# The branch projection of a gated merge as three fp32r products of split operands, with all rounds of the merge written out

## The diff under test

The branch projection becomes three fp32r products too. GpSimd rounds each block of branch weights to a high part and subtracts it, beside the gate weights; ScalarE writes the rounded high part of each branch's rows (4 blocks of 128 x 576 for each branch) and VectorE the rest, in place of steps of their own in the order of the work ("split"). The high parts lie on memory that earlier stages have left. All four rounds are written out, so the loops of rounds 2 and 3 go; the transposes of the final states stay near the start of round 2, followed by the split of branch 0's rows four units on. Semaphores are merged, and the waits for the branches' rows are now for each block of split rows.

```diff
@@ -37,7 +37,7 @@
 LEVELS = (64, 32, 16, 8, 4, 2, 1)
 SLOT = 2048
 ITEMS = TP // P + NSEQ
-PEEL = 2
+PEEL = 4
 MOE_T = 24
 SPARE = MOE_T - NE
 RAW, HIS, LEAD = 10, 5, 4
...
@@ -239,7 +239,10 @@
         steps.append(("pool", "product", j))
         merge(1)
         steps.append(("pool", "out", j))
+        if j:
+            steps.append(("split", 2, j - 1))
     steps.append(("lru", "conv", 0))
+    steps.append(("split", 2, KW - 1))
     merge(1)
     steps += [("lru", "product", 0), ("lru", "sigmoids", 0)]
     for j in range(KW):
...
@@ -263,8 +266,13 @@
         steps.append(("sgu", "product", j))
         merge(1)
         steps.append(("sgu", "out", j))
+    merge(len(units) - 2 * 16 - 8)
+    steps += [("split", 1, j) for j in range(KW)]
+    merge(len(units) - 2 * 16)
+    steps.append(("states",))
+    merge(4)
+    steps += [("split", 0, j) for j in range(KW)]
     merge(len(units))
-    steps.append(("states",))
     return steps
 
 
...
@@ -401,6 +409,11 @@
         g_lo = [place(f"gate_weights_lo{b}", 2048 * b, [P, KD, P], F32R) for b in range(2)]
         g_hi = [place(f"gate_weights_hi{b}", 2048 * b + 1024, [P, KD, P], F32R) for b in range(2)]
         p_raw = [place(f"branch_weights{b}", 7168 - 1024 * b, [P, KW, P]) for b in range(2)]
+        p_lo = [place(f"branch_weights_lo{b}", 7168 - 1024 * b, [P, KW, P], F32R) for b in range(2)]
+        p_hi = [place(f"branch_weights_hi{k}", at, [P, KW, P], F32R) for k, at in enumerate((48192, 6656, 38400))]
+        ob_lo = place("branch_rows_lo", 16896, [P, 4, KW, T], F32R)
+        ob_hi = [place(f"branch_rows_hi{k}", at, [P, size, T], F32R) for k, (at, size) in
+                 enumerate(((21504, KW), (23808, KW), (36736, 2), (34432, KW), (38400, 2)))]
         ob = place("ob", 16896, [P, 4, KW, T])
         mer = place("mer", 26112, [P, KD, T])
         q_all = place("q_all", 26112, [P, KW, T])
...
@@ -544,6 +557,18 @@
         def plain_wait(eng, semaphore, value):
             eng.wait_ge(semaphore, value)
 
+        def p_hi_of(i, d):
+            return p_hi[1] if d % 2 else p_hi[0 if 8 * i + d < 17 else 2]
+
+        def ob_hi_of(branch, j):
+
+            if branch == 2:
+                return ob_hi[2 if j < 2 else 4][:, j % 2]
+            return ob_hi[branch][:, j]
+
+        def rows_before(branch, j):
+            return KW * (3 - branch) + j
+
         def tiles_used(eng):
 
             eng.wait_ge(rt_eid, 1)
...
@@ -951,13 +975,43 @@
                 act.activation(gate[:, b, :], bank[b][:, 0:HALF], ACT.Sigmoid,
                                bias=pc[:, bass.ds(col, 1)]).then_inc(free[b], 1)
 
+            def prefetch(i, d):
+                if d < NT:
+                    half = slice(None), slice(i * 512 - 1024, i * 512 - 512)
+                    act.dma_start(x_tok[0:TILES[d], d, :][half], x0_d[P * d:P * d + TILES[d], :][half]).then_inc(ld_x, 16)
+                else:
+                    slot = chunk[f"wo{d - NT + 1}"][0]
+                    half = slice(None), slice(i * KW - 2 * KW, i * KW - KW), slice(None)
+                    act.dma_start(slot_k8(slot)[half], w1024(w_out, d - NT + 1)[half]).then_inc(landed[slot], 16)
+
+            def round_rows(branch, j):
+
+                if branch == 3:
+                    act.wait_ge(hg_done, j + 1)
+                    if j == 0:
+                        act.wait_ge(hg_stored, 32 * KW)
+                        b, n = uses[f"OS{KW - 1}"]
+                        act.wait_ge(full[b], n + 1)
+                else:
+                    act.wait_ge(ob_done, rows_before(branch, j) - KW + 1)
+                if branch < 2 and j == 0:
+                    act.wait_ge(full[3], (1 - branch) * 8 + merge_base[3] + 8)
+                act.activation(ob_hi_of(branch, j), ob[:, branch, j], ACT.Copy).then_inc(ob_hi_done, 1)
+
             for step in taking_order(steps[2 * NT:], {"z": 2, "kv": 2, "merge": 1}):
-                if step[0] == "z":
+                if step[0] == "split":
+                    round_rows(step[1], step[2])
+                elif step[0] == "z":
                     z_out(step)
                 elif step[0] == "kv":
                     kv_out(step[1])
                 elif step[0] == "hgrn":
+                    if step == ("hgrn", "norm", KW - 1):
+                        for j in range(KW - 1):
+                            round_rows(3, j)
                     hgrn(step[1], step[2])
+                    if step == ("hgrn", "norm", KW - 1):
+                        round_rows(3, KW - 1)
                 elif step[0] == "lru":
                     lru(step[1], step[2])
                 elif step[0] == "merge":
...
@@ -965,6 +1019,8 @@
                         act.wait_ge(hg_done, KW)
                         act.wait_ge(rows_filled, 16)
                     merge_unit(plain_wait, step[1], step[2])
+                    if step[1] >= 2 and step[2] % 2:
+                        prefetch(step[1], step[2] // 2)
                 elif step[:2] == ("sgu", "norm") and step[2] < NT:
                     deviation(n_ln, TILES[step[2]])
                     n_ln += 1
...
@@ -1374,13 +1416,13 @@
                     for n, (w, x) in enumerate(pairs):
                         m = mm(bank[half][:, 0:HALF], w[d % 2][:, k, :], x[:, k, cols], k == 0 and n == 0, k == KD - 1 and n == 2)
                 m.then_inc(full[half], 1)
-                if isinstance(i, int) and (i, u) == (0, 0):
-                    pe.wait_ge(hg_done, KW)
-                wait(pe, p_landed[d % 2], i * 64 + 16 * (d // 2 + 1))
+                wait(pe, p_lo_done, i * 8 + (d + 1))
                 wait(pe, free[2 + half], i * 8 + (merge_base[2 + half] + u // 2))
                 for k in range(KW):
-                    rhs = ob[:, bass.ds(3 - i, 1), k, half * HALF:half * HALF + HALF].rearrange("p a n -> p (a n)")
-                    m = mm(bank[2 + half][:, 0:HALF], p_raw[d % 2][:, k, :], rhs, k == 0, k == KW - 1)
+                    if u == 0:
+                        pe.wait_ge(ob_lo_done, rows_before(3 - i, k) + 1)
+                    m = three(bank[2 + half][:, 0:HALF], p_hi_of(i, d)[:, k, :], p_lo[d % 2][:, k, :],
+                              ob_hi_of(3 - i, k)[:, cols], ob_lo[:, 3 - i, k, cols], k == 0, k == KW - 1)
                 m.then_inc(full[2 + half], 1)
 
             pe.wait_ge(ld_masks, 16)
...
@@ -1392,13 +1434,8 @@
                 elif step[0] == "hgrn":
                     hgrn(step[1], step[2])
                 elif step[0] == "merge":
-                    if step[2] == 0:
-                        if step[1]:
-                            for j in range(KW):
-                                released(f"pp{j}")
-                                released(f"ps{j}")
                     merge_unit(plain_wait, step[1], step[2])
-                elif step[0] != "states" and step[1] != "product":
+                elif step[0] == "split" or step[0] != "states" and step[1] != "product":
                     pass
                 elif step[0] == "pool":
                     j = step[2]
...
@@ -1434,11 +1471,6 @@
                         for j in range(KW):
                             m = pe.transpose(ps[0:rows, P * j:P * j + P], src(j), ident)
                         m.then_inc(fu, 1)
-
-            pe.wait_ge(sgu_done, KW)
-            with pe.Fori(PEEL, 4) as i:
-                for u in range(16):
-                    merge_unit(loop_wait, i, u)
 
             def token_major(name, x, w, t):
 
...
@@ -2089,9 +2124,21 @@
                 wait(dve, free[nb], i * 8 + (merge_base[nb] + u // 2 + 1))
                 dve.tensor_tensor(o, o, prod[:, half, :], ALU.add).then_inc(mer_add, 1)
 
+            def rest_of_rows(branch, j):
+                dve.wait_ge(ob_hi_done, rows_before(branch, j) + 1)
+                dve.tensor_tensor(ob_lo[:, branch, j], ob[:, branch, j], ob_hi_of(branch, j).bitcast(F32),
+                                  ALU.subtract).then_inc(ob_lo_done, 1)
+
             for step in taking_order(steps, {"merge": 1}):
                 if step[0] == "hgrn":
+                    if step == ("hgrn", "norm", KW - 1):
+                        for j in range(KW - 1):
+                            rest_of_rows(3, j)
                     hgrn(step[1], step[2])
+                    if step == ("hgrn", "norm", KW - 1):
+                        rest_of_rows(3, KW - 1)
+                elif step[0] == "split":
+                    rest_of_rows(step[1], step[2])
                 elif step[0] == "pool":
                     pool(step[1], step[2])
                 elif step[0] == "merge":
...
@@ -2102,10 +2149,6 @@
                     {"conv": lru_conv, "gate": lru_gate, "scan": lru_scan}[step[1]](step[2])
                 elif step[0] == "sgu":
                     sgu(step[1], step[2])
-            with dve.Fori(PEEL, 4) as i:
-                for u in range(16):
-                    merge_unit(loop_wait, i, u)
-
             def freed(name, ins):
 
                 b, n = uses[name]
...
```

(72 more changed lines are left out.)

## The computation

```python
def mixer_block(x, conv_buf, h0, pool_buf, s0, pos0, lb, p):
    z = jnp.einsum('btd,de->bte', x, p['w_in']) + p['b_in']
    u, v, yg, xb, c, q, f, i, go, gz = jnp.split(z, SPLIT_POINTS, axis=-1)
    o_a, v_rows = chunk_sgu(u, v, ...)                        # branch 0
    h, h_new = rg_lru(causal_conv(xb, ...), h0, ...)
    o_b = jax.nn.gelu(yg) * h                                 # branch 1
    o_c, pool_new = pool_mixer(c, pool_buf, ...)              # branch 2
    o_d, s_new = hgrn2(q, f, i, go, s0, lb, ...)              # branch 3
    branches = jnp.stack([o_a, o_b, o_c, o_d], axis=2)
    proj = jnp.einsum('btgc,gcd->btgd', branches, p['w_branch'])      # 512 -> 1024 per branch
    gates = jax.nn.sigmoid(gz.reshape(B, T, N_BRANCH, D_MODEL))
    y = jnp.einsum('btd,de->bte', jnp.sum(gates * proj, axis=2), p['w_out'])
```

## The kernel as it stood

| what | before |
| --- | --- |
| time, median of 3 runs | 1447.47 us (1446.07 to 1449.24) |
| the profiled execution, span | 1444.2 us |
| TensorE matmuls busy | 1313.3 us (91%) |
| VectorE busy | 810.9 us (56%) |
| ScalarE busy | 557.8 us (39%) |
| GpSimd busy | 461.2 us (32%) |
| matmuls of the branch projection | x512, busy 134.5 us, mean 405 ns |
| matmuls of the gates | 3 x 512, busy 164.1, 152.6 and 152.5 us |

### Its profile

How to read it: one execution, slowest core, us unless ns; L and a number is a source line. 1 busy time by engine, 2 the same in 40 slices (tenths; PEclk the granted TensorE clock), 3 DMA queues, 4 the chain that set the end, 5 groups by cost and what they waited for, 6 DMA issues and landing times.

```text
span 1444.2 us, 20949 instructions
## 1 busy us (share of the span) xinstructions
PE 1313.3 (91%) x8333; PEld 1174.6 (81%) x8333; DVE 810.9 (56%) x1075; ACT 557.8 (39%) x779; POOL 461.2 (32%) x329
## 2 busy tenths in 40 slices
PE   4997998989999897999999999987994999999985
PEld 4997998989888786889999889874993788888872
DVE  7138275483725677732232253133547799999866
ACT  1343421525320454410000001244214787888853
POOL 8465655554335332223333501501001000000042
PEclk9998999999999999999999999999895999999997
DMA  7453323332212221223434600628316899999973
GB/s 245 153 205 104 110 83 104 109 97 74 61 55 85 87 67 44 66 74 102 120 103 133 192 0 1 219 75 320 141 69 228 309 401 411 411 411 413 409 261 96
DMA packets 154958, 240.00 MB, mean 166 GB/s; under 512 B 7728, under 2 KB 112361, under 8 KB 146545
## 3 DMA queue, kind: packets, MB, share of 16 engines
q1 hardware_dynamic: 131616, 177.98, 35.2%
q0 software_dynamic: 15856, 51.53, 10.1%
q10 hardware_dynamic: 7393, 9.20, 1.8%
HBM read 218.80 MB, written 24.60 MB: 169 GB/s over the span
## 4 chain that ended last, share of the span: by engine, by line
PE 48%; ACT 3%; DVE 3%; issue 1%; DMA 1%; POOL 0%; DVEq 0%; POOLq 0%; ACTq 0%
PE bank L1181 46%; ACT kv_t L792 1%; PE bank L1646 1%; DMA kv_v<-in_cache_mem_v_dram 1%; PE bank L1206 0%; PE bank L1654 0%; PE bank L1509 0%; ACT pT L792 0%; ACT hs L1163 0%; DVE x_tok L1768 0%; DMA xg<-x_scratch,table 0%; DMA yb<-expert_rows,ints 0%; ACT hs L1159 0%; POOL ya L2638 0%; DVE x_tok L2401 0%
## 5 line engine op out<-in xcount | busy, mean ns | idle before, releaser
L2148 DVE TENSOR_TENSOR expert_weights_lo<-expert_weights,expert_weights_hi 128x2048 fp32r<-128x2048 f32 x96 | 218.4, 2290 | 34.7 <-ACT expert_weights_hi L1072 33.5
L1072 ACT ACTIVATE expert_weights_hi<-expert_weights 128x2048 fp32r<-128x2048 f32 x96 | 182.7, 1916 | 13.8 <-PE bank L1181 13.7
L1181 PE MATMUL bank<-x_hi,gate_weights_hi 128*128 128x288 f32 x512 | 164.1, 321 | 12.1 <-ACT gate L951 11.5
L1181 PE MATMUL bank<-x_lo,gate_weights_hi 128*128 128x288 f32 x512 | 152.6, 298 | 0.0
L1181 PE MATMUL bank<-x_hi,gate_weights_lo 128*128 128x288 f32 x512 | 152.5, 298 | 0.0
L1181 PE MATMUL bank<-x_hi,mixer_weights_hi 128*128 128x288 f32 x448 | 138.4, 309 | 0.9 <-ACT q_all L832 0.9
L1181 PE MATMUL bank<-x_lo,mixer_weights_hi 128*128 128x288 f32 x448 | 135.1, 301 | 0.0
L1181 PE MATMUL bank<-x_hi,mixer_weights_lo 128*128 128x288 f32 x448 | 134.8, 301 | 0.0
L1181 PE MATMUL bank<-ob,branch_weights 128*128 128x288 f32 (+1 forms) x512 | 134.5, 405 | 0.0
L2458 POOL TENSOR_TENSOR mixer_weights_lo<-mixer_weights,mixer_weights_hi 128x1024 fp32r<-128x1024 f32 x52 | 128.2, 2466 | 4.2
L951 ACT ACTIVATE gate<-bank,pc 128x288 f32<-128x288 f32 x64 | 31.9, 501 | 227.5 <-PE bank L1181 224.8
(11 more groups left out here) (450 smaller groups left out, 3251.8 us busy)
## 6 DMA issues: line engine op xcount, KB each, us to landing
expert_weights<-in_e_wg_dram SPq DMA_DIRECT2D x32, 1024.0 KB, 9.4
expert_weights<-in_e_wu_dram SPq DMA_DIRECT2D x32, 1024.0 KB, 10.2
expert_weights<-in_e_wd_dram SPq DMA_DIRECT2D x32, 1024.0 KB, 10.0
mixer_weights<-in_w_in_dram SPq DMA_DIRECT2D x36, 512.0 KB, 4.1
gate_weights<-in_w_in_dram SPq DMA_DIRECT2D x32, 512.0 KB, 4.0
branch_weights<-in_w_branch_dram SPq DMA_DIRECT2D x32, 256.0 KB, 3.7
kv_k<-in_cache_mem_k_dram POOLq DMA_DIRECT2D x8, 1024.0 KB, 7.4
kv_v<-in_cache_mem_v_dram POOLq DMA_DIRECT2D x8, 1024.0 KB, 6.0
```

Of the source, the lines that this page charges most:

```text
L1072: act.activation(w_hi[n % HIS][:], w_raw[n % RAW][:], ACT.Copy).then_inc(w_hi_done, 1)
L1181: return pe.matmul(out, lhsT, rhs, start=start, stop=stop)
L2148: dve.tensor_tensor(w_lo[n % RAW][:], w_raw[n % RAW][:], w_hi[n % HIS][:].bitcast(F32), ALU.subtract).then_inc(w_lo_done, 1)
```

## On the chip

About level: a run takes 0.32% more time than it did.

The changed kernel takes 1449.29 us (median of 20 runs, 1445.22 to 1455.27); the kernel before, timed in the same comparison, 1445.46 us (20 runs). The ratio is 1.0032, 95% interval 1.0020 to 1.0044: slower by a third of a per cent.

The account below looks back on a forecast made before the run. TensorE was taken to set the merge's pace. Gains of 11 us in the later rounds and 5 in the interleaved ones, less 1 for late rows, made 15 us: forecast 1431 us, range 1423 to 1441.

Parts of the forecast that it names:

- The pace of a unit: Merge, each 288-column unit: twelve fp32r products 0.133 us apart, no slower first product, save 0.34 us, 21.8 us over 64 units.
- Half of the gain lost in the interleaved rounds: Rounds 0 and 1, where TensorE already waits for VectorE and ScalarE: only 5 us of 11 counted as gain.
- These run beside TensorE: Splits of branch blocks and rows on GpSimd, ScalarE and VectorE: overlapped with TensorE, costing 1 us in all.
- Rows just in time: Starts of rounds 0 and 2: first split rows come just before they are needed, costing 1 us in all.
- The strongest way to the other side: Interleaved rounds: GpSimd's strict block order makes GpSimd and VectorE the bound, losing 25 us, ending near 1451 us; chance unstated.

## Afterwards

### Why the prediction was wrong

**Outright.** The change was forecast at 1431 us and took 1449.29, slower by 0.32% (0.20 to 0.44%) than the 1445.46 of the kernel before. TensorE's products became as cheap as forecast; the splitting that feeds them cost more than they saved, and the larger part of that, 12.5 us, is GpSimd's splitting of the weight blocks, which holds up VectorE. With neither the weight blocks split by GpSimd nor the rows' rests subtracted by VectorE, the kernel took 1430.5 us; with the block splits put back, 1442.3; with both, which is the change, 1449.3.

**The pace of a unit: right.** The sum took the projection's twelve fp32r products at the pace of the gate's, 0.133 us apart, with no slow first product behind them: 0.34 us a unit. Measured: 0.344 us over the last 29 units, 9.98 us, all of it kept, since there TensorE is busy throughout.

**Half of the gain lost in the interleaved rounds: right, as far as it was tested.** The first two rounds were written down by half because TensorE there waits for VectorE and ScalarE; the half itself was assumed. Without GpSimd's block splits and VectorE's subtractions the first 34 units won 6.35 us of 11.7. TensorE's idle time there was 21.82 us where the kernel before has 18.49, and the rest went to a mean granted clock of 0.95 where it was 0.96. ScalarE's rounding of the rows was still in; that it has no part in this is not shown.

**"These run beside TensorE", 1 us in all: the step that failed.** The splits were priced by their lengths on engines with room and charged only where rows are needed at once. They cost 19.1 us of the first 34 units: 213.40 us without them, 225.85 with the block splits, 232.46 with the row subtractions as well, 12.5 us and 6.6 us. (These come from one profiled execution of each; the medians above, 11.7 and 7.0 us apart, agree.) Of the 19.1 us, 15.1 are TensorE idle (36.89 us against 21.82) and 4.0 the same 1327 matmuls busy for longer (195.57 us against 191.58), at a mean granted clock of 0.93 against 0.95. So the sum was 21.7 - 5.35 - 19.06 = -2.7 us (a gain below zero), which is the trace's 370.75 - 368.02 us.

The larger part is GpSimd's. It had room (60.86 of 175 us busy), and no wait of TensorE for it shows in these rounds. But VectorE's operations with two inputs in SBUF can be held until GpSimd's subtraction ends: one of 128x64 that takes 0.28 us alone took 1.28 us beside a branch block's subtraction. The proof is the kernel before with that GpSimd work added on a spare tile that nobody reads: VectorE's busy time rose from 134.6 to 148.9 us over the first 32 units with no added instruction, these units took 9.1 us more, and the kernel 9.3 us (ratio 1.0060, 1.0042 to 1.0079). VectorE's work on the LRU branch is what TensorE meets there: its waits for the convolution were 6.4 us in the kernel before, 12.0 with that work added, and 13.9 in the changed kernel.

The Trainium skill has this in "GPSIMD Engine Reference", section Specifications: the SBUF interfaces are shared with VectorE, and contention is named for VectorE instructions "with two SBUF inputs" among others. The trace agrees, and with that work added tells the kinds apart: `mer + prod`, two inputs in SBUF, went from 541 to 1033 ns; `gate x bank`, one of them in PSUM, stayed at 452, and the reciprocal, one input, at 3754. One input alone does not keep an operation free, though: in the same run two `TENSOR_SCALAR` operations of 128x64 took 2.33 and 2.37 us, where the kernel before has 0.30, and ended within 0.05 us of GpSimd's subtraction.

**Rows just in time.** The 1 us allowed for the starts of rounds 0 and 2 was too small at round 2. All four row subtractions of the LRU branch stood right ahead of it, beside GpSimd's two subtractions: 7.14 us for work of four times 0.75. TensorE's first unit of the round took 11.97 us where 6.07 were enough, and the next lost 1.07 us at the half clock granted behind the gap. Splitting these rows earlier won those 7.0 us, gave 3.2 back in the rounds before, and left the kernel level with the one before (0.9991, 0.9971 to 1.0011).

**The strongest way to the other side.** It was named with nearly the right time (1451 us) and put aside for the forecast, with no chance stated: GpSimd takes its blocks in strict order, the padding of the pool branch's rows stands behind them, and the rounds become bound by GpSimd and VectorE, 25 us in all. The first 34 units did lose 24.4 us against the full gain (11.7 and 12.7), but not in that way, so the near number is luck. The order did not matter: VectorE stood 1.2 us in all ahead of its first sums over the padded rows before, and 0.3 us after. GpSimd costs by what it holds up on VectorE. A hint stood in the trace of the kernel before, from 640 to 800 us: beside the gate blocks' splits, `mer + prod` took 896 ns on average where `gate x bank` of the same shape took 455.

```profile
L2090 DVE TENSOR_TENSOR mer<-mer,prod 128x288 f32<-128x288 f32 x32 | 28.7, 896 | 4.6
```

**Open.** GpSimd's rounding and its subtraction were not run apart, so how the 12.5 us divide between them is not known. The rounding holds VectorE too: in the changed kernel a copy of 128x15 elements took 0.52 us beside one, where 0.17 is usual, and ended with it. Writing the loops out was not run by itself; the last 29 units, all in former loop rounds, win just the products' 0.344 us each.

### What to carry to other kernels

Before giving an idle GpSimd elementwise work, ask what VectorE does in that stretch: if many of VectorE's operations read two tensors from SBUF and TensorE waits for them, charge part of GpSimd's time to VectorE's chain. Here 35.3 us of added GpSimd work cost the kernel 9.3. A saving on TensorE counts in full only where TensorE is busy throughout; elsewhere price the operand preparation first. Prepare operands a round ahead of their use, and expect part of the gain back as a cost where they move to.

### What the runs showed of the hardware

A VectorE operation with two inputs in SBUF that meets a GpSimd subtraction can be held until that one ends, small as it is itself. In round 0 of the changed kernel an operation of 128x16 elements, 0.17 us in the kernel before, took 2.26 us:

```profile
463.22 2.35 POOL L2566 TENSOR_TENSOR gate_weights_lo<-gate_weights,gate_weights_hi 128x1024 fp32r<-128x1024 f32 x1
463.34 2.26 DVE L1997 TENSOR_TENSOR ob<-small,cpad 128x16 f32<-128x16 f32 x1
```

And four plain float32 matmuls of 288 columns, with the slower first product behind them, cost only 0.34 us more than twelve fp32r products: 5.13 against 4.79 us a unit.
